# The output projection of the convolution block as seven block products a pair of panels, with the squares of the next norm added by GpSimd

### Which function is being tuned?

```python
def rmsnorm_2(x, g):
    y = x * lax.rsqrt(jnp.mean(x * x, axis=-1, keepdims=True) + EPS)
    return y * g

def short_conv_mixer(xn, w_in, conv_w, w_out):
    b, c, h = jnp.split(xn @ w_in, 3, axis=-1)
    u = causal_dwconv(c * h, conv_w)          # 3 taps along the sequence
    return (b * u) @ w_out                    # w_out: 1024 x 1024, "out2"

# layer 0 of the second block
x = x + short_conv_mixer(rmsnorm_2(x, attn_norm[0]), a_w_in[0], a_conv[0], a_w_out[0])
x = x + conv_ffn(rmsnorm_2(x, ffn_norm[0]), ffn_w_up[0], ffn_conv[0], ffn_w_down[0])
```

### Which lines change?

Out2 becomes one of the stages with block products. In the convolution stage, VectorE and ScalarE split the first four tiles by halves as they come, subtract the halves (t1), and for the last four tiles make the further differences (t2, t3, t4), in the buffers that the feed-forward stages use; the h panel is scaled straight into the padded buffer. PE runs `down_pairs` in place of eight plain panels. Behind each pair ScalarE squares and splits x and VectorE makes the low part of x; the sum of the squares, which VectorE made before, moves to GpSimd, at fixed panels of its queue.

```diff
-FOLDED = [("ff1", 0), ("ff1", 1), ("ff1", 2)] + [(f"ffn_{_l}", _n) ...]
+FOLDED = [("ff1", 0), ("ff1", 1), ("ff1", 2)] + [("out2", 0)] + [(f"ffn_{_l}", _n) ...]
+TOTALLED = [("out2", 0)]
...
+    if name == "out2":
+        return START["out2"], DT
...
+TOTAL_OF = {("out2", 0): S_FFN0, ("ffn_0", 2): S_ATTN1}
+NORM_OF = {("out2", 0): (X_FFN0, "ffn_0"), ("ffn_0", 2): (X_KV, "kv")}
...
 @block.gpsimd
+            def sum_squares(s, m):
+                pool.wait_ge(squared, 8 * s + m + 1)
+                if m == 0:
+                    return
+                if m > 1:
+                    pool.wait_ge(summed, 8 * s + m)
+                of = squares[:, 0, :] if m == 1 else sum_sq[:, :]
+                nc.gpsimd.tensor_tensor(sum_sq[:, :], of, squares[:, m % 2, :], ALU.add).then_inc(summed, 2 if m == 1 else 1)
+            def totals_behind(p):
+                for key in TOTALLED:
+                    p0, tiles = down_stage(*key)
+                    tiles_at = {p0 + 5: (0, 1), p0 + 7: (2, 3), p0 + 9: (4, 5, 6, 7)}
+                    for m in tiles_at.get(p, ()):
+                        sum_squares(TOTAL_OF[key], m)
             for p in range(N_PANELS):
                 low(p)
+                totals_behind(p)
                 low_t23_behind(p)
...
 @block.scalar
             def down_pairs(key):
...
                     high(p + FEED + 1)
+                    if j > 0 and key in TOTALLED:
+                        square_and_split(key, 2 * j - 2)
+                        square_and_split(key, 2 * j - 1)
...
+                if key in TOTALLED:
+                    square_and_split(key, DT - 2)
+                    square_and_split(key, DT - 1)
+                    split_total(TOTAL_OF[key])
+            def square_and_split(key, m):
+                act.wait_ge(evicted, down_stage(*key)[0] + m + 1)
+                square_x(TOTAL_OF[key], m)
+                split_x(m, NORM_OF[key][1], B)
...
             for m in range(DT):
-                p = S["conv_ch"] + 2 * m
+                p, key, h = S["conv_ch"] + 2 * m, ("out2", 0), DT // 2 * P
                 high(p + FEED)
                 high(p + FEED + 1)
+                if m == DT - 1:
+                    high_of_sum(PAIR_AT[p + 2], 0, h)
+                    high_of_sum(PAIR_AT[p + 2], 1, h)
                 act.wait_ge(hid_raw, m + (8 * FF1_CHUNKS + 1))
-                split(a_hi[:, m, :], conv_o[:, m % 2, :]).then_inc(hid_high, 1)
-            residual(S["out2"], S_FFN0, "ffn_0", B)
-            split_total(S_FFN0)
+                high_tile(key, m, keep[m] if m < DT // 2 else hidden(m), a_hi)
+                if m == DT - 1:
+                    high_of_sum(PAIR_AT[p + 2], 2, h)
+                    high_t23(key, m)
+                    high(p + 2 + FEED)
+                    copy_a21(PAIR_AT[p + 2] + 1, DT)
+                    high_t4(key, m)
+                else:
+                    high_sums(key, m, a_hi)
+                if m == DT - 2:
+                    copy_a21(PAIR_AT[p + 4], DT)
+            down_pairs(("out2", 0))
...
 VectorE
             def down_pairs(key):
...
                         add_crossing(p0, j)
+                        if key in TOTALLED:
+                            low_pair(key, 2 * j - 2)
...
                 add_third(p0, DT // 2 - 1)
+                if key in TOTALLED:
+                    low_pair(key, DT - 2)
+                    rest_of_total(TOTAL_OF[key])
+            def low_pair(key, m0):
+                n, name = NORM_OF[key]
+                for m in range(m0, m0 + 2):
+                    low_x(n, m, name, B)
...
             for m in range(DT):
                 p, j = S["conv_ch"] + 2 * m, m % 2
-                scale_out(conv_c[:, j, :], p).then_inc(evicted, 1)
-                scale_out(conv_t[:, j, :], p + 1).then_inc(evicted, 1)
+                scale_out(conv_t[:, j, :], p).then_inc(evicted, 1)
+                if m == DT - 1:
+                    sum_rest(PAIR_AT[p + 2], DT)
+                scale_out(padded[:, j, 2:SEQ + 2], p + 1).then_inc(evicted, 1)
                 dve.wait_ge(evicted, p + 2)
-                link(v.tensor_tensor(padded[:, j, 2:SEQ + 2], conv_c[:, j, :], conv_t[:, j, :], ALU.mult))
+                link(v.tensor_tensor(padded[:, j, 2:SEQ + 2], padded[:, j, 2:SEQ + 2], conv_t[:, j, :], ALU.mult))
                 link(convolve(conv_u[:, j, :], padded[:, j, :], [gain("a_conv", m + t * DT) for t in range(3)]))
-                v.tensor_tensor(conv_o[:, j, :], conv_u[:, j, :], conv_b[:, m, :],
+                key, k2 = ("out2", 0), DT // 2
+                v.tensor_tensor(keep[m] if m < k2 else hidden(m), conv_u[:, j, :], conv_b[:, m, :],
                                 ALU.mult).then_inc(hid_raw, 1)
-                low_hid(m + (HID_CONV + 1), m, conv_o[:, j, :], A)
-            residual(S["out2"], S_FFN0, X_FFN0, "ffn_0", B)
-            rest_of_total(S_FFN0)
+                if m < k2:
+                    low_first(key, m, A)
+                    t1(key, m)
+                    low_t1(key, m, A)
+                elif m < DT - 1:
+                    t2_t3(key, m - k2, k2)
+                    low_rest(key, m - k2, A, k2)
+                    t4(key, m - k2, k2)
+                    low_t4(key, m - k2, k2)
+                    if m == DT - 2:
+                        sum_first(PAIR_AT[p + 4], DT)
+                        sum_third(PAIR_AT[p + 4], DT)
+                else:
+                    low_of_sum(PAIR_AT[p + 2], 0, DT)
+                    last_tile(key, A)
+            down_pairs(("out2", 0))
...
 TensorE
-            for part in ((0, 7), (7, DT)):
-                for m in range(2):
-                    product(S["out2"] + m, a_hi, a_lo, DT, hid_low, HID_CONV, part)
-            linear(S["out2"] + 2, DT - 2, a_hi, a_lo, None, None)
+            down_pairs(("out2", 0), A)
```

More of the change, by code:

```diff
@@ L48 @@
 HALF = SEQ // 2
-FOLDED = [("ff1", 0), ("ff1", 1), ("ff1", 2)] + [(f"ffn_{_l}", _n) for _l in range(2) for _n in range(3) if (_l, _n) != (0, 2)]
+FOLDED = [("ff1", 0), ("ff1", 1), ("ff1", 2)] + [("out2", 0)] + [(f"ffn_{_l}", _n) for _l in range(2) for _n in range(3) if (_l, _n) != (0, 2)]
+TOTALLED = [("out2", 0)]
 def down_stage(name, n):
@@ L119 @@
 S_MIX, S_FFN, S_FFN0, S_ATTN1, S_FFN1 = range(5)
+TOTAL_OF = {("out2", 0): S_FFN0, ("ffn_0", 2): S_ATTN1}
 X_MIX, X_FFN, X_ATTN0, X_FFN0, X_KV, X_Q, X_FFN1 = range(7)
-HID_HEADS, HID_MIX, HID_FF1, HID_CONV, HID_FFN0, HID_ATTN, HID_FFN1 = 0, 8, 16, 24, 32, 38, 46
+NORM_OF = {("out2", 0): (X_FFN0, "ffn_0"), ("ffn_0", 2): (X_KV, "kv")}
+HID_HEADS, HID_MIX, HID_FF1, HID_CONV, HID_FFN0, HID_ATTN, HID_FFN1 = 0, 8, 16, 24, 24, 30, 38
 RAW_CONV = 8 * FF1_CHUNKS
```

### Where does the old version spend its time?

How to read it: one execution, slowest core, us unless ns; L and a number is a source line. 1 busy time by engine, 2 the same in 40 slices (tenths; PEclk the granted TensorE clock), 3 DMA queues, 4 the chain that set the end, 5 groups by cost and what they waited for, 6 DMA issues and landing times.

```text
span 2004.1 us, 28874 instructions
## 1 busy us (share of the span) xinstructions
PE 1996.7 (100%) x11386; PEld 1690.9 (84%) x11386; DVE 1200.4 (60%) x1985; ACT 902.4 (45%) x1389; POOL 900.7 (45%) x388
## 2 busy tenths in 40 slices
PE   9999999999999999999999999999999999999999
PEld 7888888888989898888888989888877778898988
DVE  4688878734747454434557557444367755755757
ACT  6445556534535434512434334246367743433423
POOL 4344444644545444444445445443422234544544
PEclk9999999999999999999999999999999999999999
DMA  5222222443333233322322333233321123233322
GB/s 181 79 91 74 85 85 74 127 140 95 105 97 113 86 106 95 105 92 88 105 95 95 105 95 110 88 97 95 95 64 53 53 85 95 95 106 95 113 85 98
DMA packets 55286, 192.49 MB, mean 96 GB/s; under 512 B 6128, under 2 KB 6640, under 8 KB 55152
## 3 DMA queue, kind: packets, MB, share of 16 engines
q1 hardware_dynamic: 55152, 190.65, 29.9%
HBM read 188.53 MB, written 2.10 MB: 95 GB/s over the span
## 4 chain that ended last, share of the span: by engine, by line
PE 97%; DVE 1%; DMA 1%; issue 0%; SPq 0%; ACT 0%; DVEq 0%; ACTq 0%
PE ps L1887 25%; PE ps L1889 25%; PE ps L1888 25%; PE ps L1909 5%; PE ps L1910 5%; PE ps L1911 5%; PE ps L2318 1%; PE ps L2284 1%; PE ps L2309 1%; PE ps L2243 1%; PE ps L2242 1%; PE ps L2241 1%; DMA w_raw<-in_panels 1%; PE ps L2085 1%; PE ps L1953 0%; PE ps L1983 0%
## 5 line engine op out<-in xcount | busy, mean ns | idle before, releaser
L440 POOL TENSOR_TENSOR w_lo<-w_raw,w_hi 128x1024 fp32r<-128x1024 f32 (+1 forms) x353 | 860.8, 2443 | 1026.3 <-ACT w_hi L485 990.9
L1887 PE MATMUL ps<-a_hi,w_hi 128*128 128x512 f32 x1152 | 456.6, 396 | 0.2 <-DVE x L1272 0.2
L1889 PE MATMUL ps<-a_hi,w_lo 128*128 128x512 f32 x1152 | 449.1, 390 | 0.0
L1888 PE MATMUL ps<-a_lo,w_hi 128*128 128x512 f32 x1152 | 448.9, 390 | 0.0
L485 ACT CAST w_hi<-w_raw 128x1024 fp32r<-128x1024 f32 (+1 forms) x353 | 362.0, 1033 | 130.2 <-PE ps L1889 45.9
L1887 PE MATMUL ps<-b_hi,w_hi 128*128 128x512 f32 x1000 | 390.1, 390 | 0.2 <-DVE x L1272 0.2
L1889 PE MATMUL ps<-b_hi,w_lo 128*128 128x512 f32 x1000 | 389.2, 389 | 0.0
L1888 PE MATMUL ps<-b_lo,w_hi 128*128 128x512 f32 x1000 | 389.1, 389 | 0.0
L1044 DVE TENSOR_TENSOR arena<-ps,inv_rms 128x512 f32<-128x512 f32 x176 | 121.2, 689 | 310.2 <-PE ps L1889 292.6
L1887 PEld LDWEIGHTS ps<-a_hi,w_hi 128*128 128x128 f32 x1152 | 216.3, 188 | 47.7 <-issue 2.7
L1888 PEld LDWEIGHTS ps<-a_lo,w_hi 128*128 128x128 f32 x1152 | 216.4, 188 | 45.9 <-issue 2.2
(11 more groups left out here) (277 smaller groups left out, 3151.5 us busy)
## 6 DMA issues: line engine op xcount, KB each, us to landing
w_raw<-in_panels SPq DMA_DIRECT2D x337, 512.0 KB, 3.6
w_raw<-in_panels SPq DMA_DIRECT2D x16, 384.0 KB, 3.2
x<-in_xT SPq DMA_DIRECT2D x16, 256.0 KB, 2.7
outT<-x SPq DMA_DIRECT2D x7, 256.0 KB, 3.1
consts<-in_const SPq DMA_DIRECT2D x1, 528.5 KB, 7.8
arena<-in_rows SPq DMA_DIRECT2D x1, 256.0 KB, 5.0
arena<-in_ws SPq DMA_DIRECT2D x1, 256.0 KB, 5.3
outT<-x SPq DMA_DIRECT2D x2, 128.0 KB, 1.8
```

What stands on the lines that cost most here:

```text
L440: nc.gpsimd.tensor_tensor(w_lo[:, p % RING, 0:n], w_raw[:, p % RING, 0:n], w_hi[:, p % RING, 0:n].bitcast(F), ALU.subtract).then_inc(w_low, 1)
L1887: nc.tensor.matmul(o, wh, hi[:, kt, :], start=(kt == 0), stop=False)
L1888: nc.tensor.matmul(o, wh, lo[:, kt, :], start=False, stop=False)
L1889: ins = nc.tensor.matmul(o, wl, hi[:, kt, :], start=False, stop=(kt == tiles - 1))
```

### What were the times without the change?

| | |
|---|---|
| median of 3 runs | 2006.23 us (2005.51 to 2006.60) |
| the profiled execution, its own time | 2005.84 us |
| its span in the trace | 2004.1 us |
| busy: PE, VectorE (DVE), ScalarE (ACT), GpSimd (POOL) | 1996.7, 1200.4, 902.4, 900.7 us |
| granted TensorE clock over the span | 1.00 |
| chain that ended last: PE | 97% |

### What was predicted before the run?

The prediction took TensorE to bound the kernel and summed -4.0 for the matmuls, +2.1 at the entry, +0.8 for late operations and +0.3 at the exit to -0.8 us, giving 2005.4 us, range 2002.4 to 2009.8.

### Faster or slower?

Change in run time: +0.26%.

| | before | after |
|---|---|---|
| median | 2006.18 us (10 runs, 2005.32 to 2007.23) | 2011.24 us (10 runs, 2009.93 to 2013.22) |
| ratio | | 1.0026, 95% interval 1.0017 to 1.0034 |
| the profiled execution, its own time | 2005.84 us | 2009.93 us |
| its span | 2004.1 us | 2008.1 us |
| PE busy, share of the span | 1996.7 us, 100% | 1995.1 us, 99% |

The kernel became slower by 5.1 us. The profiled execution is the fastest of the ten after, so the trace accounts for 4.1 us of it; five of the other nine list a granted clock of 0.999 in place of 1.000 and took 2011.23 to 2013.22 us.

A forecast was written before the change was run, and what follows sets the result against it.

The forecast's parts named there:

- The change can remove at most 4.0 us: In out2: block products take 40.00 us for 336 matmuls against 44.00 plain, so at most 4.0 us, 0.2%, saved.
- The entry stall: At out2's start: 33 matmuls cover 3.9 us before the last convolution tile; 1.9 us stall, about 0.2 more for late scaling.
- The allowance of 0.8 us for late operations inside out2: Inside out2: 0.8 us for late sums of weight blocks and late additions to x.
- The exit: At out2's end: first ffn_0 product covers over 4 us before needing the last two tiles of x; 0.3 us allowed.
- The strongest way to the other side: Inside out2: low parts wait out GpSimd, VectorE bounds, three pairs lose 2 us each; about 2010.6 us; slower by over 0.2%: 0.16.

### Why was the prediction wrong?

It forecast 2005.4 us, within 0.2% of the kernel before, and the kernel took 2011.24 us, above the range (2002.4 to 2009.8).

The main cause is that VectorE's multiply of c by h, with both operands in SBUF, came to run beside GpSimd's subtractions and was held until they were done. In the last two tiles of the convolution it took 2.9 and 2.4 us for 0.7. With the convolution chain in PSUM, so that this multiply has one operand there, and nothing moved in any queue, the kernel took 2007.36 us, 3.9 us less (3.0 less between the two profiled executions).

The cause acts ahead of the stage that was changed. The block products give each tile a longer chain of differences and splits, and the next weight casts stand behind it in ScalarE's queue; GpSimd's subtractions follow the casts and reach into the next tile's multiply. In the kernel before, GpSimd's pair ended 0.9 us ahead of that multiply. With the chain in PSUM, where no multiply was held, it still ended 0.5 us into the second to fifth and 1.9 us into the last one (0.3 us of each from a slower first tap in PSUM), so the longer chain alone brings the two together. A held multiply also delays its own tile, and so the casts behind it: over the first tiles, whose chains are alike, its duration grew from 0.79 us in the second to 1.04 in the fifth, and behind the longer splits of the second half to 2.15, 2.86 and 2.43. How much of the loss this feedback adds is not shown, and no kernel with earlier casts was run.

- **"The change can remove at most 4.0 us" was right.** Block products at 0.119 us a matmul fill 40.0 of the plain 44.0 us. With both losses taken out (the chain in PSUM, and six low parts of x left out) out2 took 42.63 us, 1.4 us under the plain stage: the 4.0 less an entry stall of 2.3 and some tenths. That kernel took 2004.88 us, 0.9993 of the kernel before, with an interval (0.9984 to 1.0002) that still takes in no change.
- **The entry stall, PE's wait for the last convolution tile at the start of out2, was the step that failed: given as 2.1 us, it measured 4.6.** The last convolution tile reached PE 8.5 us behind the last product (955.44 to 963.98), and the 33 matmuls ahead of it cover 3.9. The prediction took the chain's durations from the kernel before, although the change moves what GpSimd does beside it. Of the 2.7 us that the tile came later than before, 1.7 is the held multiply, and 1.0 the last scaling, which began that much late (956.58), behind sums of weight blocks that the held multiply of the tile before had put off (allowed: 0.2). The prediction knew that GpSimd can hold an operation with both operands in SBUF, 2.88 us in its own rows, but asked it only of the low parts inside out2, not of this multiply. With the chain in PSUM the scaling began less than 0.2 us late and the stall was 2.3 us, close to the predicted term.
- **The convolution stage ahead was left out of the sum.** From its first product to its end it took 88.5 us where it took 87.1, 1.4 more, 0.8 of it a wait of PE for weights. With the chain in PSUM that wait was gone.
- **The allowance of 0.8 us for late operations inside out2 was too small: the rest of the stage, 46.8 less 40.0 and 4.6, is 2.2 us.** The mechanism was named, low parts of x that wait out GpSimd, but it struck one pair of tiles out of three in the profiled execution: two operations took 3.55 us where they take 1.41, and PE waited 1.6 us for an addition to x behind them. Without six of these operations the kernel took 2008.59 us, 2.65 less than the changed kernel (1.4 less between the profiled executions, and the two intervals overlap). In the other two pairs the two operations took 1.41 us and PE did not wait, so VectorE's load (40.45 us busy in 46.79, the held time counted as busy) is not what bounded the stage.
- **The exit, 0.3 us for ffn_0's wait for the last tiles of x, cost nothing:** the first product of ffn_0 followed the last block product without a wait.
- **"The strongest way to the other side", 2010.6 us, came near the measured time by luck:** it had three pairs losing 2 us each inside out2. One pair lost time in the trace, and most of the loss lay before out2 and at its entry.
- **GpSimd's sums of squares, which the change adds, cost nothing that could be measured:** without them the kernel took 2010.46 us, with the same waits.

In the profiled execution -4.0 for the matmuls, +4.6 at the entry and +2.2 inside make out2 2.8 us longer, and the convolution stage adds 1.4: 4.2 us, where the span grew by 4.0. The stages ahead and behind differ by some tenths. The other microsecond of the median's 5.1 was not in the profiled execution, and it stays open where it lies.

### What carries over to other kernels?

Before an operation's duration is taken over into the sum, ask whether the change moves what GpSimd does beside it: where both operands are in SBUF, the duration holds only for a GpSimd that stays idle meanwhile. Give each operation of a critical VectorE chain an operand in PSUM, as the convolutions of the feed-forward stages of this kernel do already; here it cost 0.26 us a tile, since the first tap took 0.75 us in place of 0.49. And look at what stands in ScalarE's queue behind a lengthened chain, since a weight cast waits there as well. A saving of 0.2% on the bounding engine leaves no room for one such collision.

### What did the runs show of the hardware?

- A VectorE operation with both tensor operands in SBUF and a GpSimd subtraction excluded each other: 0.70 us became 2.86 and 2.43, and the end fell right behind that of the subtraction. The same multiply with one operand in PSUM kept 0.69 us beside the same subtractions. The Trainium skill, SBUF — State Buffer, section "SBUF: two separate sides", tells of a port pair that the two engines share under an exclusive lock, held for a whole instruction. The traces agree, with these numbers.
- It goes both ways: GpSimd's subtraction, 2.40 us alone, took 2.83 us where one of VectorE's low parts had begun 0.16 us before it; with the chain in PSUM two subtractions beside such operations took 5.65 us in place of 4.75. By the same section, "SBUF: two separate sides", of the Trainium skill, SBUF — State Buffer, the one that starts first keeps the pair for its whole instruction and the other blocks. The trace agrees: the low part still ran for 0.59 us, and the subtraction grew by 0.43.
- The held time shows as a longer duration of the operation, not as idle time of VectorE. No row of the waits names it; it is found only by comparing durations of one form.
- 256-column matmuls with a new 128x128 weight each went at 0.119 us, the weight loads back to back, where half of a 512-column one would be 0.113. So seven eighths of the work took 40.0 us, where the 192 plain matmuls at 0.2266 us make 43.5 and seven eighths of them 38.1.
